# Reordering a hand-planned hybrid decoder block on eight cores: start, tile order, PSUM banks, GELU, mixer streams

## The chip, the cores and the metric

The kernel runs on all 8 cores of one Trainium2 chip, one sequence of the batch on each core. The cores exchange nothing. The metric is the time in device microseconds of the slowest core; the median of three executions stands for a kernel. TensorE (PE) does the matmuls, ScalarE (ACT) the table functions, VectorE (DVE) the elementwise work, and SyncE (SP) and GpSimd (POOL) issue the transfers.

## The reference, cut to what matters

```python
c_act = silu(c)                                  # (B, 1024)
sh1, sc1, gt1, sh2, ... = split(c_act @ w_mod + b_mod, 9)
ada = lambda x, g, sh, sc: rmsnorm(x, g) * (1 + sc) + sh
ffn = lambda h, wi, wo: (silu(gate) * up) @ wo   # gate, up = split(h @ wi); hidden 2816
x = x + 0.5 * gt1 * ffn(ada(x, g_ffn1, sh1, sc1), w_ffn1_in, w_ffn1_out)
u_val, u_gate, u_x, u_y = split(ada(x, g_mix, sh2, sc2) @ w_in, 4)
y_conv = silu(layernorm(conv31(u_val * sigmoid(u_gate))))
xr = conv4(u_x); r, i = sigmoid(block_diag(xr))  # 8 heads of 64
h_t = a_t * h_(t-1) + sqrt(1 - a_t^2) * i * xr   # a = exp(8 r log_sigmoid(lambda))
y_rnn = gelu(u_y) * h                            # gelu in its tanh form
x = x + gt2 * (concat(y_conv, y_rnn) @ w_out)
x = x + 0.5 * gt3 * ffn(ada(x, g_ffn2, sh3, sc3), w_ffn2_in, w_ffn2_out)
out = ada(x, g_final, f_shift, f_scale)          # x is (8, 4096, 1024)
```

## The kernel before, in words

The 4096 positions of a core are 8 tiles of 512, held with the channels on the partitions as 8 pieces of 128 x 512 in fp32. The FFN before the mixer (FFN1) runs over all tiles first, and the result of each tile goes to HBM (`x1_d`). Then the mixer and the second FFN (FFN2) run over tiles 0 to 7 in order, because the convolutions and the recurrence carry state from tile to tile.

**FFN** (`ffn`): weights come as 33 slabs of 512 KB in bf16 for a pass, 22 for the first matmul (gate and up of one hidden piece in a slab) and 11 for the second, through a ring of 5 slots (`fring`). A slab of the first kind costs 16 matmuls for a tile, each 128 x 128 by 128 x 512; a tile takes 528. In FFN1 two tiles share each slab: groups (0, 1), (2, 3), (4, 5), and then 6 and 7 alone. In the first group the slabs are read as fp32 from the inputs by a converting transfer on POOL's queue and written back as bf16 (`b1_d`) for the later groups. Gate goes through a Silu on ACT into `sgf`, then DVE multiplies by up (`evict`). The weights of the mixer (14 slabs) and of FFN2 (33) are converted from HBM to HBM by POOL during FFN1 (`casts`, `casts2`), at steps that `tick` counts.

**Conditioning**: 88 products with rows of `w_mod` (512 KB each) are made on DVE (`mod_gen`), with the transfers through the five mixer weight slots. The first 16 are scale and shift of the first norm, the next 8 its gate `gth1`; 64 are spread over the later pairs.

**Mixer**: `m_gen` normalizes a tile, starts the streams `r_gen` (recurrence; projections, GELU, gates, scan) and `c_gen` (convolutions as matmuls on the four shifted copies in `urep`, layer norm), waits for both, then does the output projection and the norm for FFN2, and only then goes on to the next tile. Its weights use two rings of 2 and 3 slots. `o_gen` makes the last norm and stores the output.

**The order of work** is made by a planner in the program itself. Each stream is a generator of operations with an estimated cost; `run_streams` always emits the operation that can start first by the estimate, less a bias of its stream (`b_f`, `b_m`). The result is one fixed program for each engine. Within an engine nothing overtakes: an operation whose semaphore is late holds up all behind it. PSUM has 8 banks of 128 x 512 fp32: 0 to 3 are the FFN's (`bankF`, two for each slab and tile), 4 to 7 the mixer's and the norms' (`bankM`). There are three activation buffers (`hpool`) and four `x` buffers, the fourth of which shares its space with the mixer's buffers, so that three are left from the mixer's start on. The flag `pairs` says that the three pairs are through.

In the trace all matmuls but the convolution's have line 422, ACT operations line 399, DVE operations lines 402 to 414, products of the conditioning line 570.

## Time and profile before

| | |
|---|---|
| median of three executions | 2485.97 us (2462.51, 2485.97, 2488.73) |
| profiled execution | 2488.86 us, span of its slowest core (core 0) 2487.3 us |
| spans of the other cores | 2482.9 us (core 1), 2455.7 to 2463.3 us (cores 2 to 7) |
| mean granted TensorE clock | 0.969 and 0.968 (cores 0 and 1), 0.980 to 0.981 (cores 2 to 7) |
| busy: PE, DVE, ACT | 92%, 45%, 39% of the span |
| HBM read, written | 431.05 MB, 75.50 MB |

The span runs from the first to the last instruction of core 0; 1.6 us of the profiled execution lie outside it. PE's rows are matmuls, PEld's the loads of the stationary operand, one for each matmul; of the matmul records some 2% are missing, of the loads none. The granted clock is that of TensorE, as a share of full speed.

### The profile page before, as it was taken

To read this page: it belongs to the slowest core of one execution; us is meant where nothing else is said; L and a number is where in the kernel's file an instruction comes from. 1 tells how busy PE (TensorE), PEld (TensorE's weight loads), DVE (VectorE), ACT (ScalarE), POOL (GpSimd) and SP (SyncE) were. 2 spreads that over 40 slices of the span, in tenths; PEclk is the share of its full clock that TensorE was granted. 3 is DMA by queue.
4 is the path that set the end of the run, shared out by engine and by line. 5 is a ranking of instruction groups with operands and counts; after the bars stand their busy time and mean duration, and the time that the engine had idled before them with its cause. 6 is when DMAs were issued, how large, how long until landed. Compare 5 with 4: busy or idle time off the path is not lost.

```text
span 2487.3 us, 33533 instructions; the slowest of 8 cores (2455.7 to 2487.3 us)
## 1 busy us (share of the span) xinstructions
PE 2284.9 (92%) x10906; PEld 1018.6 (41%) x11120; DVE 1125.8 (45%) x1805; ACT 976.4 (39%) x1472; POOL 89.7 (4%) x174
## 2 busy tenths in 40 slices
...
GB/s 249 187 185 160 174 254 182 170 168 263 225 191 168 258 166 178 246 168 174 216 163 152 214 163 169 202 166 191 180 172 200 155 180 212 141 188 141 151 178 93
DMA packets 126634, 459.62 MB, mean 185 GB/s; under 512 B 16912, under 2 KB 33680, under 8 KB 122640
## 3 DMA queue, kind: packets, MB, share of 16 engines
...
HBM read 431.05 MB, written 75.50 MB: 204 GB/s over the span
## 4 chain that ended last, share of the span: by engine, by line
PE 82%; ACT 6%; DMA 5%; issue 3%; DVE 3%; SPq 1%; DVEq 0%; ACTq 0%; POOL 0%; POOLq 0%
PE ps L422 80%; DMA sb_cs<-wmod 3%; ACT L399 2%; PE ps L931 2%; DMA sb_fs<-b 2%; ACT sb_sgf L399 1%; DVE sb_rstdm L406 1%; DVE sb_ntmp L402 1%; ACT sb_hb L399 1%; DVE sb_x L402 0%; ACT sb_mbuf L399 0%; DMA sb_cs<-bm 0%; ACT sb_rstdm L399 0%; SPq L921 0%; ACT sb_x L399 0%
## 5 line engine op out<-in xcount | busy, mean ns | idle before, releaser
L422 PE MATMUL ps<-sb_hb,sb_fs 128*128 128x512 bf16 x5519 | 1264.6, 387 | 83.1 <-ACT sb_sgf L399 31.7
L422 PEld LDWEIGHTS ps<-sb_hb,sb_fs 128*128 128x128 bf16 x5632 | 557.0, 99 | 777.9 <-issue 198.1
L422 PE MATMUL ps<-sb_hidA,sb_fs 128*128 128x512 bf16 x2245 | 511.7, 384 | 17.7 <-ACT sb_sgf L399 11.0
L399 ACT ACTIVATE sb_sgf<-ps 128x512 f32<-128x512 f32 x352 | 207.0, 590 | 541.3 <-PE ps L422 504.7
L406 DVE TENSOR_TENSOR sb_hidA<-ps,sb_sgf 128x512 bf16<-128x512 f32 x286 | 197.3, 691 | 409.3 <-PE ps L422 250.1
L422 PEld LDWEIGHTS ps<-sb_hidA,sb_fs 128*128 128x128 bf16 x2288 | 225.5, 99 | 290.7 <-issue 31.8
L399 ACT ACT_TABLE_LOAD x125 | 160.4, 1283 | 226.5 <-PE ps L422 210.4
L422 PE MATMUL ps<-sb_hb,sb_cs 128*128 128x512 bf16 x1006 | 233.3, 379 | 3.3 <-DMA sb_cs<-bm 2.3
L402 DVE SCALAR_TENSOR_TENSOR sb_x<-ps,sb_gth,sb_x 128x512 f32<-128x512 f32 x128 | 95.9, 750 | 223.3 <-PE ps L422 216.4
L402 DVE SCALAR_TENSOR_TENSOR sb_ntmp<-sb_x,sb_gs,sb_rstdm 128x512 f32<-128x512 f32 x192 | 137.1, 747 | 78.4 <-ACT sb_rstdm L399 67.5
L399 ACT ACTIVATE sb_hb<-sb_ntmp,sb_modv 128x512 bf16<-128x512 f32 x192 | 134.8, 719 | 94.3 <-DVE sb_ntmp L402 94.1
L399 ACT ACTIVATE sb_ntmp<-sb_x 128x512 f32<-128x512 f32 x168 | 103.8, 626 | 141.8 <-DVE sb_x L402 98.5
L422 PEld LDWEIGHTS ps<-sb_hb,sb_cs 128*128 128x128 bf16 x1024 | 100.1, 98 | 123.4 <-issue 3.0
L406 DVE TENSOR_TENSOR sb_rstdm<-sb_rstdm,sb_ntmp 128x512 f32<-128x512 f32 x144 | 99.3, 690 | 51.3 <-ACT sb_ntmp L399 45.5
L422 PE MATMUL ps<-sb_hidB,sb_fs 128*128 128x512 bf16 x518 | 118.7, 383 | 0.5
L422 PE MATMUL ps<-sb_hb,sb_rs 128*128 128x512 bf16 x499 | 116.0, 379 | 0.8
L406 DVE TENSOR_TENSOR sb_hidB<-ps,sb_sgf 128x512 bf16<-128x512 f32 x66 | 45.6, 692 | 149.7 <-PE ps L422 141.6
L391 POOL DMA_DIRECT2D y<-sb_x x64 | 34.7, 542 | 1222.7 <-ACT sb_x L399 739.5
L422 PEld LDWEIGHTS ps<-sb_hidB,sb_fs 128*128 128x128 bf16 x528 | 52.1, 99 | 63.8 <-issue 4.5
L402 DVE SCALAR_TENSOR_TENSOR sb_ub<-sb_sgm,ps 128x512 bf16<-128x512 f32 x32 | 21.9, 686 | 120.9 <-PE ps L422 120.9
L402 DVE SCALAR_TENSOR_TENSOR sb_xr<-sb_ux,sb_vecs,sb_xr 128x512 f32<-128x512 f32 x96 | 72.0, 750 | 8.5 <-DVE sb_xr L411 0.5
L422 PEld LDWEIGHTS ps<-sb_hb,sb_rs 128*128 128x128 bf16 x512 | 49.9, 98 | 60.7 <-issue 1.0
...
## 6 DMA issues: line engine op xcount, KB each, us to landing
...
```

Source lines behind the costliest of these rows:

```text
L391: return Op(eng, lambda h: [h.dma_start(out=out_ap, in_=in_ap)], reads, writes, dma=sem, nbytes=nbytes)
L399: return Op(ACT, lambda h: [h.activation(out=out, in_=in_, func=func, **kw)], reads, writes, cost, tset)
L402: return Op(DVE, lambda h: [h.scalar_tensor_tensor(out=out, in0=in0, scalar=scalar, in1=in1, op0=op0, op1=op1)], reads, writes, cost)
L406: return Op(DVE, lambda h: [h.tensor_tensor(out=out, in0=in0, in1=in1, op=op)], reads, writes, cost)
L422: out.append(h.matmul(ps[:, bank, :], lhsT=l, rhs=r, start=(first and k == 0), stop=(last and k == n - 1)))
L931: out.append(h.matmul(ps[32 * q:32 * q + 32, b, :], lhsT=sl[:, 8 * (c % 2) + r, 32 * q:32 * q + 32], rhs=urep[q][:, c % 2, 4 * r:4 * r + T ...
```

## The change

It has these parts.

1. Start: the 16 products that FFN1's norm needs are used in four waves of two pieces, so that the first matmuls go out piece by piece. The first weight slab is asked for after product 7 and the next ones after product 14, not all after product 16. The second tile's x is asked for after product 9. The two tiles of the first pair run as separate streams (`ffn_in`).
2. Tiles: the pairs are (2, 3), (4, 5), (0, 1). Tiles 0 and 1 stay in SBUF and are neither stored to nor read back from `x1_d`. The order is FFN1 of 6, FFN2 of 0, FFN1 of 7, FFN2 of 1 to 7. The casts of the FFN2 weights are all out before FFN2 of tile 0: 24 in the pairs and 9 in FFN1 of tile 6 (20 and 13 before, the 13 over tiles 6 and 7).
3. PSUM: one pool of 8 banks. The FFN may hold up to 6 if 2 stay free, the others up to 4 (`Share`).
4. GELU: Square on ACT, a DVE operation, Tanh on ACT, a DVE operation, in place of the Gelu function, one channel block at a time.
5. Mixer: the output projection and its norm are a stream of their own (`mb_gen`); the five weight slots are shared by three rings of at most two (`SRing`).
6. Planner: from product 17 on, a product is placed only when the planned PE time is 8 us past the planned arrival of its row. FFN's bias on ACT and DVE falls from 1.2 to 0.3. Each cast waits for the cast six before it, where it waited for none.

```diff
-    n_single = min(2, n_tiles - 2)
-    pairs = [(2 * p, 2 * p + 1) for p in range((n_tiles - n_single) // 2)]
-    singles = list(range(2 * len(pairs), n_tiles))
+    assert n_tiles == 8
+    pairs = [(2, 3), (4, 5), (0, 1)]
+    singles = [6, 7]
     groups = [list(p) for p in pairs] + [[t] for t in singles]
+    jobs = [(1, g) for g in groups[:4]] + [(2, [0]), (1, [7])] + [(2, [t]) for t in range(1, n_tiles)]
...
-        s_cast = [newsem(f"s_cast{k}") for k in range(4)]
-        bankF = Pool([0, 1, 2, 3], [[r] for r in r_bank])
-        bankM = Pool([4, 5, 6, 7], [[r] for r in r_bank])
+        s_cast = [newsem(f"s_cast{k}") for k in range(8)]
+        r_cast = RL(8)
+        banks = Pool(range(8), [[r] for r in r_bank])
+        class Share:
+            def __init__(self, base, spare, cap):
+                self.held = 0
+            def take(self, n):
+                if self.held + n > self.cap:
+                if self.held + n > self.base and len(banks.free) - n < self.spare:
+                    return None
+                got = banks.take(n)
+                if got is not None:
+                    self.held += n
+                return got
...
+        bankF = Share(4, 2, 6)
+        bankM = Share(4, 0, 4)
...
-        r_start = Res()
+        r_start = RL(2)
-        for g in range(len(groups)):
+        for g, (half, _) in enumerate(jobs):
             for s in range(NF1):
-                if g == 0:
-                    fplan.append(load_cast(w1_d[s], [r_start]))
+                if half == 2:
+                    fplan.append(load_bf(fslots, r_fs, s_fs, b2_d[s], r_b2[s]))
+                elif g == 0:
+                    fplan.append(load_cast(w1_d[s], [r_start[min(s, 1)]]))
                 else:
                     fplan.append(load_bf(fslots, r_fs, s_fs, b1_d[s], r_b1[s]))
...
+        fring.open = False
+        NCT = 6
...
+            for s in range(NMW):
+                (rplan if s < 4 else cplan if s < 10 else oplan).append(
+                    load_bf(rslots + cslots, r_rs + r_cs, s_rs + s_cs, bm_d[s], r_bm[s]))
+        wslots = rslots + cslots
...
+            def pump(self):
+                while wfree and self.issued < len(self.plan) and self.issued - self.freed < self.cap:
+                    wfree.sort(key=lambda i: (max(r_ws[i].tw, r_ws[i].tr), i))
+                    si = wfree.pop(0)
+                    self.slot[self.issued] = si
+                    self.plan[self.issued](si)
+                    self.issued += 1
...
+        def pump_w():
+            for ring in (cring, rring, oring):
+                ring.pump()
+
+        rring = SRing(rplan, 2)
+        cring = SRing(cplan, 2)
+        oring = SRing(oplan, 2)
...
-                k = ncast[0] % 4
+                k = 2 + ncast[0] % 6
                 ncast[0] += 1
-                core.emit(dma(PL, dst, src, [gate], [r_dst], s_cast[k], MB))
+                core.emit(dma(PL, dst, src, [gate], [r_dst, r_cast[k]], s_cast[k], MB))
...
+                if k >= 16:
+                    yield lambda: PE.clock > r_ms[k % NM].tw + 8.0 or fring.freed >= 3 * NF1 - 2
...
-                if k == 7 or k == 15:
-                    hf = 0 if k == 7 else 1
-                    yield addb(8 + 4 * hf, 12 + 4 * hf, r_gs1[hf])
-                    yield gsop(gs1, 8 + 4 * hf, 12 + 4 * hf, V_G1, r_gs1[hf])
-                    yield addb(4 * hf, 4 * hf + 4, r_sh1[hf])
-                if k == 15:
-                    flags.add("mod1")
+                if k < 16 and k % 4 == 3:
+                    j = k // 4
+                    yield addb(8 + 2 * j, 10 + 2 * j, r_gs1[j])
+                    yield gsop(gs1, 8 + 2 * j, 10 + 2 * j, V_G1, r_gs1[j])
+                    yield addb(2 * j, 2 * j + 2, r_sh1[j])
+                    flags.add(("mod1", j))
...
+                    if wave and fc % 2 == 0:
+                        yield flag(("mod1", fc // 2))
...
-                    allowed = None if len(g) == 2 else (0, 1, 2)
+                    allowed = None if gi < 2 else (0, 1, 2)
...
-                    if t >= 2:
+                    if gi >= 1:
                         yield fring.has(12)
-                    yield dma(PL, xs[si][:], x_d[t], [], r_x[si], s_x[si], 2 * MB)
+                    gate = []
+                    if t == groups[0][1]:
+                        yield flag("x1go")
+                        gate = [r_modr[order[8]]]
+                        yield lambda: r_modr[order[8]].w is not None
+                    yield dma(PL, xs[si][:], x_d[t], gate, r_x[si], s_x[si], 2 * MB)
...
+                    if first:
+                        flags.add(("h1", t))
+                    yield from apply(xs[si], r_x[si], hslot[t], gs1, sh1, r_gs1, r_sh1, wave=first)
+                    first = False
...
+        def ffn_in(j, t, gi, used, hflag, evict, phase1):
+            yield flag((hflag, t))
+            for cg in range(FC):
+                yield fring.has(cg)
+                hi = hslot[t]
+                got = yield lambda: bankF.take(2)
+                bg, bu = got
+                for half, b in ((0, bg), (8, bu)):
+                    if cg == 0:
+                        for kc in range(8):
+                            yield (lambda kc=kc: r_hb[hi][kc].w is not None)
+                            op = mm(b, [(sl[:, half + kc, :], hbs[hi][:, kc, :])], [r_sl, r_hb[hi][kc]], first=(kc == 0), last=(kc == 7))
+                            yield op
+                    else:
+                        op = mm(b, [(sl[:, half + kc, :], hbs[hi][:, kc, :]) for kc in range(8)], [r_sl] + r_hb[hi])
+                        yield op
+                used[cg] += 10
+                if used[cg] == 11 * gi:
+                    fring.done(cg)
+                    tick(op, phase1)
+                yield from evict([(bg, bu, j, cg)])
+            flags.add(("fin", j))
...
+            if base == 0:
+                used = [0] * FC
+                for j, t in enumerate(g):
+                    streams.append(Stream(f"F{j}", ffn_in(j, t, gi, used, hflag, evict, phase1), b_f))
+                for j in range(gi):
+                    yield flag(("fin", j))
+            else:
+                for t in g:
+                    yield flag((hflag, t))
+            for cg in range(0 if base else FC, FC):
...
-                w_in = min(NF1, max(0, 20 * (len(pairs) - 1) // 2))
+                w_in = 24
...
-                n2 = NF1 * len(singles)
-                bg.extend([(npair + (j + 0.5) / (NF1 - w_in) * n2 * 0.8, "w") for j in range(NF1 - w_in)])
+                bg.extend([(npair + (j + 0.5) / (NF1 - w_in) * NF1 * 0.6, "w") for j in range(NF1 - w_in)])
...
+            for gi, (half, g) in enumerate(jobs):
+                if half == 2:
+                    while casts2:
+                        emit_cast(casts2, tickres[0])
+                    t = g[0]
+                    yield from ffn([t], k, lambda t: xslot2[t], gth3, r_gth3, "h3", "x3c", None)
+                    k += NF1
+                    flags.add(("f2", t))
+                    continue
...
+                    if t < 2:
+                        xslot2[t] = si
+                        flags.add(("lx", t))
+                        continue
...
-            while casts2:
-                emit_cast(casts2, tickres[0])
-            for t in range(n_tiles):
-                yield from ffn([t], k, lambda t: xslot2[t], gth3, r_gth3, "h3", "x3c", None)
-                k += NF1
-                flags.add(("f2", t))
...
-            for t in range(n_tiles):
+            for t in range(2, n_tiles):
                 yield flag(("x1", t))
+                if t < 6:
+                    yield flag(("xl", 7))
...
-            got = yield lambda: bankM.take(3)
-            b0, b1, b2 = got
-            yield proj(b0, slA, r_slA, 0, hi)
-            yield proj(b1, slA, r_slA, 1, hi)
-            yield proj(b2, slB, r_slB, 0, hi)
-            g_act = lambda c, b: act(gy[:, c, :], ps[:, b, :], AF.Gelu_apprx_tanh, [r_bank[b]], [r_gy[c]], tset="G", cost=0.6)
-            yield [g_act(0, b0), proj(b0, slB, r_slB, 1, hi), g_act(1, b1), g_act(2, b2), g_act(3, b0)]
...
+            for c in range(4):
+                got = yield lambda: bankM.take(1)
+                yield proj(b, sl, r_sl, c % 2, hi)
+                q = c % 2
+                yield act(abuf[q][:], ps[:, b, :], AF.Square, [r_bank[b]], [r_ab[q]])
+                yield stt(abuf[q][:], abuf[q][:], 1.0 / 0.044715, ps[:, b, :], ALU.add, ALU.mult, [r_bank[b]], [r_ab[q]], 0.69)
+                yield act(abuf[q][:], abuf[q][:], AF.Tanh, [], [r_ab[q]], scale=math.sqrt(2.0 / math.pi) * 0.044715, tset="S")
+                yield stt(gy[:, c, :], abuf[q][:], 1.0, ps[:, b, :], ALU.add, ALU.mult, [r_ab[q], r_bank[b]], [r_gy[c]], 0.69)
+                bankM.give(b)
...
-                    yield tt(hbs[hi][:, 4 + c, :], mbuf[q][:], gy[:, c, :], ALU.mult, [r_mb[q], r_gy[c]], [r_hb[hi][4 + c]], 0.67)
+                    yield stt(hbs[hi][:, 4 + c, :], mbuf[q][:], 0.5, gy[:, c, :], ALU.mult, ALU.mult, [r_mb[q], r_gy[c]], [r_hb[hi][4 + c]], 0.75)
...
+            streams.append(Stream("MB", mb_gen(), b_m))
...
+                if i > 0:
+                    yield lambda: ("R", i - 1) in flags and ("C", i - 1) in flags
                 streams.append(Stream(f"R{i}", r_gen(i, hi), b_m))
                 streams.append(Stream(f"C{i}", c_gen(i, hi), b_m))
...
+        def mb_gen():
+            for i in range(n_tiles):
                 yield lambda: ("R", i) in flags and ("C", i) in flags
-                k0 = NCT * i + 6
...
         def head_gen():
+            for j, kk in ((0, 6), (1, 13)):
+                yield lambda: r_modr[order[kk]].w is not None
+                r_start[j].w = r_modr[order[kk]].w
+                r_start[j].tw = r_modr[order[kk]].tw
+                if j == 0:
+                    fring.pump(1)
+                    flags.add("x1go")
+                    yield flag(("xl", groups[0][1]))
+            fring.open = True
+            fring.pump()
+            yield lambda: ticks[0] > 0
...
-        b_f = {"pe": 0.0, "act": 1.2, "dve": 1.2, "sp": 0.0, "pool": 0.0}
+
+        b_f = {"pe": 0.0, "act": 0.3, "dve": 0.3, "sp": 0.0, "pool": 0.0}
```

## Rows read from the trace of the kernel before

**Rows 1.** The page: busy time, share of the span and instructions of each engine.

```profile
PE 2284.9 (92%) x10906; PEld 1018.6 (41%) x11120; DVE 1125.8 (45%) x1805; ACT 976.4 (39%) x1472; POOL 89.7 (4%) x174
```

**Rows 2.** Windows of core 0: stretch, length, busy time (instructions) by engine, clock, DMA.

```profile
0.00:75.00 75.00, 8.38 (x26) 3.06 (x27) 42.35 (x75) 28.97 (x43) 5.12 (x13) 0.99 0.85 229
75.00:265.00 190.00, 189.05 (x859) 85.95 (x876) 45.79 (x70) 27.34 (x46) 15.38 (x29) 0.99 0.86 189
265.00:291.00 26.00, 18.66 (x85) 8.29 (x86) 17.89 (x26) 15.96 (x24) 0.53 (x1) 0.96 0.70 162
291.00:455.00 164.00, 162.70 (x608) 67.49 (x621) 57.46 (x88) 41.73 (x65) 6.62 (x13) 0.81 0.80 199
565.00:610.00 45.00, 32.95 (x144) 14.43 (x145) 12.67 (x20) 6.06 (x9) 3.14 (x6) 0.89 1.00 257
800.00:860.00 60.00, 32.78 (x134) 13.94 (x136) 5.58 (x11) 3.58 (x6) 2.70 (x5) 0.77 0.87 259
860.00:960.00 100.00, 91.16 (x451) 40.26 (x459) 43.08 (x68) 54.82 (x83) 1.97 (x4) 0.97 0.64 172
1100.00:2350.00 1250.00, 1202.65 (x6090) 538.20 (x6207) 662.04 (x1069) 644.10 (x959) 29.86 (x55) 0.99 0.54 176
2350.00:2487.00 137.00, 110.63 (x503) 49.77 (x511) 39.02 (x57) 37.44 (x57) 8.65 (x16) 0.93 0.41 139
```

**Rows 3.** Windows of the stretch 310 to 454 on core 2, columns as above.

```profile
310.00:454.00 144.00, 138.87 (x637) 62.33 (x635) 57.07 (x89) 37.80 (x61) 6.57 (x13) 0.99 0.94 238
```

**Rows 4.** Waits of TensorE, whole span: waiter, awaited, total us, times, longest.

```profile
PE ps L422 <- DVE sb_sqb L406: 71.0, 6, 40.7
PE ps L422 <- ACT sb_sgf L399: 42.7, 29, 3.7
PE ps L422 <- DMA sb_fs<-b: 29.4, 3, 22.6
```

**Rows 5.** Waits of TensorE from 1000 to 2350 us.

```profile
PE ps L422 <- ACT sb_sgf L399: 33.9, 24, 3.7
```

**Rows 6.** Groups of instructions by line: count, busy us, mean ns, idle before.

```profile
L931 PE MATMUL ps<-sb_urep,sb_cs 128*32 128x512 bf16 x1024 | 61.1, 380 | 0.5 <-issue 0.5
...
L399 ACT ACT_TABLE_LOAD x125 | 160.4, 1283 | 226.5 <-PE ps L422 210.4 <-DMA sb_cb<-cb 6.5 <-DVE sb_varb L410 3.3
...
L402 DVE SCALAR_TENSOR_TENSOR sb_ub<-sb_sgm,ps 128x512 bf16<-128x512 f32 x32 | 21.9, 686 | 120.9 <-PE ps L422 120.9
```

**Rows 7.** Timeline of the start: start us, length, engine, operation, wait before it.

```profile
49.02 2.65 POOL L391 DMA_DIRECT2D sb_fs<-w  x5 [22.07 <-DVE sb_modv L406]
...
63.54 5.33 PE L422 MATMUL ps<-sb_hb,sb_fs 128*128 128x512 bf16 x16
...
72.92 1.43 PE L422 MATMUL ps<-sb_hb,sb_fs 128*128 128x512 bf16 x5 [4.04 <-ACT sb_hb L399]
```

**Rows 8.** DMA queue of the GpSimd issues, 75 to 265 us: packets, MB, share.

```profile
q0 software_dynamic: 3880, 17.32, 56.8%
```

**Rows 9.** Timeline from 594 us.

```profile
594.50 1.23 DVE L570 SCALAR_TENSOR_TENSOR sb_junk<-sb_rs,sb_cb 128x1024 bf16<-128x1024 f32 x1 [16.10 <-DMA sb_rs<-wmod]
...
596.49 5.08 PE L422 MATMUL ps<-sb_hb,sb_fs 128*128 128x512 bf16 x16 [10.32 <-DVE sb_hidB L406]
```

**Rows 10.** TensorE timeline at 855 us.

```profile
854.99 5.31 PE L422 MATMUL ps<-sb_hb,sb_fs 128*128 128x512 bf16 x15 [22.56 <-DMA sb_fs<-b]
```

**Rows 11.** Timeline of one mixer burst, 1131 to 1134 us.

```profile
1131.42 1.28 ACT L399 ACT_TABLE_LOAD   x1
...
1133.46 3.15 PE L422 MATMUL ps<-sb_hidA,sb_fs 128*128 128x512 bf16 x7 [3.68 <-ACT sb_sgf L399]
```

**Rows 12.** TensorE timeline of tile 0 in the mixer, 899 to 1049 us.

```profile
899.98 0.38 PE L422 MATMUL ps<-sb_sqb,sb_ones 128*128 128x512 bf16 x1
...
1019.29 7.07 PE L422 MATMUL ps<-sb_hb,sb_cs 128*128 128x512 bf16 x31
...
1048.64 0.38 PE L422 MATMUL ps<-sb_sqb,sb_ones 128*128 128x512 bf16 x1
```

105 lines of the change are left out of this document (56 added, 49 removed).

## The prediction

> **What bounds the kernel now.** I read the page first: TensorE is busy 92% of the span, the other engines under half [rows 1]. So the question is what TensorE waits for, and what its clock was. The windows give it by stretch: weight loads in a stretch (none are missing, unlike the matmul records) times the price of one matmul is what TensorE had to do there, and the rest is loss. The price comes from the undisturbed stretch 75 to 265 us: 189.05 / 876 = 0.2158 us [rows 2]. A convolution matmul runs beside three others and costs 61.1 / 1024 = 0.060 us [rows 6]. The whole work is 11120 loads, 1024 of them the convolution's: 10096 x 0.2158 + 61 = 2240 us. The span is 2487, so 247 us are lost, and the change can only win from these. By stretch [rows 2]:
>
> - Start, 0 to 75: 27 x 0.2158 = 6 us of work, 69 lost.
> - 265 to 291: 86 loads, 18.6 of 26, 7.4 lost.
> - 291 to 455: 621 loads, 134 of 164, 30 lost. TensorE was busy, but at a granted clock of 0.81, between its two levels of 1.2 and 2.4 GHz.
> - 565 to 610: 145 loads, 31.3 of 45, 13.7 lost.
> - 800 to 860: 136 loads, 29.3 of 60, 30.7 lost.
> - 860 to 960: 459 loads with 64 of the convolution (85.2 + 3.8), 11 lost.
> - 1100 to 2350, the mixer with FFN2: 6207 loads with 896 of the convolution, 1146 + 53 of 1250, 51 lost, or 7 for each of seven tiles.
> - 2350 to 2487: 511 loads, 110.3 of 137, 26.7 lost. This is the last norm and the output.
>
> That makes 239; the rest lies in stretches not shown. Next come the waits that end last there. At the start it is the norm's sum (`sqb`), 71.0 us over the span, which stands ahead of the first weights' matmuls in TensorE's queue [rows 4]. At 594 a conditioning product on DVE had waited 16.1 us for its row, and the FFN's multiply behind it held TensorE for 10.3 [rows 9]. At 855 a weight slab was late by 22.6 us, most of the 29.4 us that TensorE waits for weights in all [rows 4, 10]. In the mixer stage it is the Silu: 33.9 of the span's 42.7 us, in 24 waits of at most 3.7 [rows 4, 5].
>
> **The change part by part.** The sum is made on the profiled execution, 2488.9 us, 1.6 over its span and 2.9 above the median of the runs.
>
> *Start.* Today the first five weight casts are asked for at 49.0, after product 16; 16 matmuls run from 63.5, and at 72.9 the steady stream begins [rows 7]. The 16 early ones are worth 3.5 us, so the start counts as 69.4. The changed order holds back the second x (2 MB) and brings the first slab (1 MB as fp32) forward. Up to product 16 about as many bytes must land as now, so product 16 stays near 48 us. But the norm of the first tile is then done to three quarters, and its first 16 matmuls end near 52. From there slabs set the pace. A cast costs, by the queue's share, 0.568 x 190 us = 108 us for 17.3 MB [rows 8], 6.2 us/MB, or 3.3 us for 0.52 MB written; one write-back adds about half of that, near 5 us in all. The first tile alone would take 3.45, so it does some 4 slabs by 69 us while the second tile is normalized (about 17 us: from 49.0 to 72.9 the kernel makes the second half of one norm and a whole one). 4 x 3.45 = 14, so the start counts as 69 - 14 = 55 at worst, 49 at best. I take 52, a gain of 17, bounds 5 and 25. The converted gate weights are no longer in POOL's queue ahead of the casts; that costs nothing, they are first needed in the mixer.
>
> *Product rows placed late.* The wait at 594 came from a row that was planned to be there. With 8 us of planned slack a miss of 16.1 shrinks to 8, of which the FFN's two pairs in flight hide most. Gain 10 of 13.7, bounds 0 and 13.7. Behind the product on DVE stand only the FFN's multiplies, which is why it matters.
>
> *Tiles 0 and 1 stay.* At 808 us two x stores, two x loads (2 MB each), five mixer slabs and the FFN's slabs went out together. The 8 MB of x leave that place: nothing is stored after the pair (0, 1), and tile 6 was loaded long before. What remains there is 2.5 MB of mixer slabs and the FFN's own, plus 9 casts in 20 slab steps of 3.45 us, 9 x 3.3 = 30 us of DMA time in 69. I count the wait of 22.6 and most of the other 6.8 in that group as gone (27), and 2 us of the slow clock after it: 29 of the 41.7 lost from 800 to 960, bounds 8 and 38. The new wait of each cast is for one six steps earlier, over 40 us back, so POOL's queue (x stores and loads behind it) does not feel it. FFN2 of tile 0 now has only FFN1 of tile 6 as cover, not of 6 and 7. Tile 0's mixer took from its norm at 900 to the second norm at 1048.6, so 149 us, plus some 8 before and 10 after: 167 [rows 12]. Cover: 528 x 0.2158 = 114 of FFN1, 52 of its own matmuls, and the projections of tile 1, 27, which the second mixer stream releases. That is 193 against 167, so nothing waits; if that cover is gone, up to 27 us come back, once.
>
> *PSUM and the mixer streams.* The 3.7 us wait at 1133 shows the pattern: a burst of Exp and Ln with two table loads stands ahead of the Silu, and TensorE has used both bank pairs [rows 11]. A third pair is 3.45 us more, about this wait. But it is given only while two banks stay free, and the FFN's lower bias lets more mixer work go ahead. I take half of the 33.9: 17, bounds 34 and a loss (below).
>
> *GELU.* It adds to each tile 4 ACT and 8 DVE operations of 0.69 (the DVE operation that reads PSUM, [rows 6]): 5.5 us of DVE for a tile whose DVE is about half busy [rows 2], and removes two table loads of 1.28 [rows 6], which pays for the added ACT work (4 x 0.6). On TensorE's path this is nothing; if DVE were late for the FFN's multiply, it would show as the slower rival.
>
> *Unchanged:* the tail of 26.7, the 7.4 at 265, and the slow stretch, which I leave at 30 - 4 = 26.
>
> Sum: 17 + 10 + 29 + 17 = 73; 2488.9 - 73 = **2416 us**.
>
> **The clock.** From 291 to 455 core 0 ran at 0.81, and 162.7 / 621 = 0.262 us a matmul; core 2, on the same die and with the same work, was granted 0.99 at that time [rows 2, 3]. From 75 to 265, as dense, core 0 had 0.99 too. So the density alone does not bring it, and three of the four times of before lie within 3 us (2486 to 2489), the fourth 24 lower. The Trainium skill ("TensorE: Matmul & The Clock Gate", Part 1) says that a whole die goes to 13/16 of the clock once three of its cores run dense matmuls, and stays there while the load lasts. That would speak against filling TensorE's gaps; the level agrees with the 0.81 here, the extent does not.
>
> **The rivals.**
>
> - *The slow stretch stays away* (as in the one low time): 2416 - 26 = 2390. For it: only two of eight cores show it. Against: most times include it.
> - *The DMA load only moves.* The first tile runs ahead and keeps ring slots, so the start gains 5, not 17; the 9 casts crowd FFN1 of tile 6 and half of the 27 us return: 2416 + 12 + 14 = 2442. For it: a DMA share of 0.86 while slabs are cast, and 0.87 at 800 [rows 2].
> - *The third bank pair is never granted,* because mixer and norms hold their four whenever it matters; the change then doesn't do what it says, and the mixer stage keeps its 51: 2433.
> - *Slower: the lower FFN bias.* Each of 22 evictions a tile passes ACT and DVE, at 0.9 us less of an advantage on each. With two bank pairs TensorE waits as soon as an eviction is more than some 2 us late (3.45 less two operations of about 0.69). If a quarter of the evictions cross that line by the 1.8 us and a little more, it is 11 us a tile, 88 in all, with no gain in the mixer stage: 2433 + 88 = 2521. It decides from the point where the Silu's waits pass some 100 us in all. For it: the Silu is already the largest wait of that stage [rows 5]. Against: ACT and DVE are about half idle there [rows 2].
> - *The clock falls to 0.81 for the whole run:* 10096 x 0.262 + 61 = 2706, and the 174 us of losses left: 2880. By the skill's rule this would be the normal case; the rows give it almost no weight.
>
> **How the numbers follow.** Forecast 2416 (2395 to 2440): 0.45. Slow stretch absent: 0.22. DMA load only moves: 0.13. Banks not granted: 0.08. Slower: 0.08. Clock: 0.02. The rest, 0.02, is no change. A measurement of this kernel tells about 1%, 25 us, from no change, so faster means under 2461: all of the second case, nearly all of the first (0.43), and most of the DMA and bank cases (0.09 and 0.07), 0.81 in all. Slower is 0.08 + 0.02 = 0.10, and 0.09 is left for no change. For 8 in 10 the range runs from 2370 (slow stretch absent and the mixer stage better than half) to 2468 (the DMA case with the cover of tile 0 partly gone).
>
> **What would show it.** In the changed profile the steady stream of matmuls should begin near 52 to 55 us, with gaps before the first slabs; no wait of TensorE for a slab over 5 us near the change to single tiles; no DVE product that waits over 10 us; Silu waits under 20 us in the mixer stage; no Gelu in ACT's groups and some 16 table loads fewer. It is wrong if TensorE waits before FFN2 of tile 0, if the Silu's waits grow, or if the clock's slow stretch gets longer or moves to cores that now lack it.

## The result, and the profile after

The changed kernel takes 2457.18 us in the median against 2483.88 us of the kernel before, in runs on the same chip; the ratio of comparable runs is 0.9892, 95% interval 0.9857 to 0.9927. So it is faster by 1.1%, some 27 us, where 73 were forecast. In some executions of any kernel one die runs at a lower granted clock, 0.81 to 0.82 in the longest of the changed kernel (2841 us), and takes up to some 16% longer; the times below are of executions without that. The profiled execution took 2438.95 us.

From the page of the changed kernel: busy time by engine, the table loads, the traffic.

```profile
PE 2271.8 (93%) x11120; PEld 1013.5 (42%) x11120; DVE 1160.2 (48%) x1875; ACT 961.9 (39%) x1483; POOL 87.1 (4%) x170
...
HBM read 426.85 MB, written 71.30 MB: 204 GB/s over the span
...
L424 ACT ACT_TABLE_LOAD x104 | 133.4, 1283 | 211.6 <-PE ps L447 188.3
```

The matmuls are the same 11120, the two kept tiles save 4.2 MB of reads and of writes, and 21 table loads are gone. So the question is again what TensorE waits for. Windows of its slowest core, columns as in [rows 2]:

```profile
0.00:75.00 75.00, 14.25 (x33) 4.40 (x34) 38.02 (x75) 26.59 (x38) 4.06 (x11) 1.00 0.88 226
75.00:265.00 190.00, 183.50 (x839) 82.62 (x838) 69.14 (x104) 56.16 (x89) 15.83 (x30) 0.98 0.80 191
265.00:291.00 26.00, 26.00 (x123) 11.76 (x121) 3.75 (x5) 0.00 (x0) 1.05 (x2) 1.00 0.58 129
291.00:455.00 164.00, 155.13 (x706) 69.50 (x705) 57.29 (x88) 38.05 (x61) 7.57 (x15) 0.98 0.88 224
565.00:610.00 45.00, 26.86 (x115) 11.59 (x114) 8.18 (x13) 4.18 (x7) 1.55 (x3) 0.77 0.99 254
800.00:860.00 60.00, 53.51 (x239) 23.45 (x237) 30.19 (x46) 36.95 (x58) 1.94 (x4) 0.94 0.75 198
860.00:960.00 100.00, 88.66 (x493) 38.87 (x492) 52.32 (x91) 39.33 (x61) 2.43 (x5) 0.95 0.64 182
1100.00:2350.00 1250.00, 1234.27 (x6238) 551.53 (x6237) 678.80 (x1091) 617.88 (x950) 34.01 (x63) 0.99 0.54 179
```

The prediction's method (length less loads at 0.2158 us, the convolution's at 0.060) turns each row into a loss. 800 to 860: 60 - 237 x 0.2158 = 9, where it was 31. 1100 to 2350, with 768 convolution matmuls in it: 1250 - 5469 x 0.2158 - 46 = 24, where it was 51. 565 to 610 went the other way: 45 - 114 x 0.2158 = 20, where it was 13.7. The start only moved its loss: 68 up to 75 us and 9 more up to 265, together what the 69 and the 7.4 at 265 were before. From 291 to 455 the loss is 12 of the 30, at a granted clock of 0.98: the stretch at 0.81 is not in this execution.

Waits of TensorE on that core, columns as in [rows 4]:

```profile
PE ps L447 <- DMA sb_fs<-b: 47.7, 7, 18.1
PE ps L447 <- ACT sb_hb L424: 26.9, 3, 13.1
PE ps L447 <- DVE sb_modv L431: 26.9, 1, 26.9
...
PE ps L447 <- DMA sb_cs<-bm: 10.9, 5, 4.5
PE ps L447 <- DVE sb_sqb L431: 9.2, 2, 6.5
PE ps L447 <- ACT sb_sgf L424: 3.7, 3, 2.4
```

The Silu has gone from 42.7 to 3.7 us; weight slabs (`sb_fs`, and `sb_cs` for the mixer) make 59 us, where `sb_fs` had 29.4 [rows 4] and `sb_cs` 2.3. The cores also differ more than before: 2413.6 to 2437.4 us here, 2455.7 to 2463.3 on the six cores of before that had no 0.81 stretch. Their mean fell by 34 us (2459 to 2425), the slowest of them by only 26.

The same loss by stretch of the span (from and to, in us), as a mean over all eight cores, for the kernels below (us; the before row's second column holds the 0.81 stretch of two cores). Weight loads, convolution matmuls and lengths are those of the windows of each core. Each edited kernel is planned anew, so stretches that an edit is not about move too; the two profiles of the changed kernel differ by up to 5 us in a column.

| kernel | 0-300 | 300-540 | 540-650 | 650-790 | 790-900 | 900-1060 | 1060-2300 |
|---|---|---|---|---|---|---|---|
| before | 80.7 | 12.3 | 11.9 | 0 | 35.6 | 8.0 | 49.4 |
| changed | 74.4 | 8.3 | 20.1 | 0 | 14.8 | 16.1 | 23.8 |
| changed, second profile | 75.3 | 7.6 | 19.4 | 0 | 15.5 | 16.2 | 28.7 |
| old start | 80.6 | 9.7 | 20.0 | 1.1 | 13.3 | 19.6 | 28.2 |
| fixed banks | 82.1 | 8.1 | 27.7 | 2.7 | 12.0 | 20.9 | 108.2 |
| bias 1.2 | 79.2 | 9.6 | 19.2 | 0 | 10.1 | 26.2 | 45.5 |
| mixer in one stream | 74.6 | 9.2 | 20.5 | 0 | 12.6 | 38.2 | 87.8 |
| old tile order | 74.5 | 4.1 | 15.9 | 0 | 35.3 | 16.2 | 32.2 |
| write-back later | 77.3 | 8.7 | 20.4 | 0.4 | 15.0 | 18.2 | 24.0 |
| write-back and second x later | 65.4 | 6.8 | 19.0 | 0 | 20.1 | 12.1 | 26.6 |
| x loads later | 74.7 | 6.3 | 6.6 | 0 | 18.6 | 11.1 | 24.3 |
| quiet steps | 74.4 | 7.4 | 0 | 5.2 | 21.5 | 17.7 | 25.6 |
| all casts in pairs | 74.8 | 13.0 | 24.5 | 0.1 | 0.3 | 16.2 | 26.8 |
| copies by GpSimd | 75.0 | 7.4 | 21.1 | 0 | 5.9 | 10.3 | 4.8 |
| copies by GpSimd, old tile order | 75.0 | 5.4 | 15.2 | 0 | 34.4 | 9.3 | 5.5 |
| copies and x loads | 73.9 | 6.7 | 7.6 | 0 | 5.1 | 10.5 | 6.1 |
| all edits | 66.4 | 3.8 | 0.3 | 10.7 | 10.6 | 12.8 | 4.7 |
| before with shared banks | 80.2 | 4.6 | 15.3 | 0 | 34.7 | 4.8 | 14.0 |
| before, copies by GpSimd | 79.9 | 7.7 | 10.6 | 0 | 35.2 | 8.2 | 45.6 |

**Four places in the changed trace.** The start, timeline as in [rows 7], TensorE, then SyncE, then DVE and POOL:

```profile
39.08 1.87 PE L447 MATMUL ps<-sb_hb,sb_fs 128*128 128x512 bf16 x4 [11.64 <-DMA sb_fs<-w]
54.07 1.25 PE L447 MATMUL ps<-sb_hb,sb_fs 128*128 128x512 bf16 x2 [13.12 <-ACT sb_hb L424]
61.60 4.66 PE L447 MATMUL ps<-sb_hb,sb_fs 128*128 128x512 bf16 x10 [6.29 <-ACT sb_hb L424]
...
38.91 0.33 SPq L416 DMA_DIRECT2D b<-sb_fs  x1
39.39 0.38 SPq L416 DMA_DIRECT2D sb_rs<-wmod  x1
39.92 1.72 SPq L416 DMA_DIRECT2D sb_cs<-wmod  x3
...
50.67 1.23 DVE L634 SCALAR_TENSOR_TENSOR sb_junk<-sb_rs,sb_cb 128x1024 bf16<-128x1024 f32 x1 [11.89 <-DMA sb_rs<-wmod]
...
58.20 1.23 DVE L634 SCALAR_TENSOR_TENSOR sb_junk<-sb_rs,sb_cb 128x1024 bf16<-128x1024 f32 x1
...
36.65 0.53 POOL L416 DMA_DIRECT2D sb_x<-x  x1 [3.79 <-DVE sb_junk L634]
57.30 2.12 POOL L416 DMA_DIRECT2D sb_fs<-w  x4 [20.13 <-DVE sb_junk L634]
```

The first slab comes early and its first matmuls run at 39, as planned. But the write-back of that slab stands in SyncE's queue ahead of the rows for products 12 to 16 and must wait for the slab to land: the rows go out from 39.4, though their slots were free from 32 on. They then share the transfers with the second x, asked for at 36.65. Product 12, which stood still until 50.67, holds the third wave, product 16 ends at 59.4 (the DVE line at 58.20), and casts 2 to 5 are asked for at 57.3, 8 us later than before.

The change from the second to the third pair:

```profile
574.64 1.23 DVE L634 SCALAR_TENSOR_TENSOR sb_junk<-sb_rs,sb_cb 128x1024 bf16<-128x1024 f32 x1 [6.69 <-DMA sb_rs<-wmod]
584.18 1.23 DVE L634 SCALAR_TENSOR_TENSOR sb_junk<-sb_cs,sb_cb 128x1024 bf16<-128x1024 f32 x1 [7.70 <-DMA sb_cs<-wmod]
...
585.97 8.93 SPq L416 DMA_DIRECT2D sb_fs<-b  x1
599.03 6.18 PE L447 MATMUL ps<-sb_hb,sb_fs 128*128 128x512 bf16 x18 [18.14 <-DMA sb_fs<-b]
```

The products still wait 6.7 and 7.7 us for their rows, but what TensorE waits for last is a weight slab, with the DMA engines at 0.99 in the window above.

FFN1 of tile 6 with the mixer of tile 0, and the end of that cover:

```profile
883.01 19.20 SPq L1034 DMA_DIRECT2D sb_urep<-sb_ub  x16
902.36 5.25 SPq L416 DMA_DIRECT2D sb_fs<-b  x5
909.30 3.15 PE L447 MATMUL ps<-sb_hb,sb_fs 128*128 128x512 bf16 x7 [10.78 <-DMA sb_fs<-b]
...
1023.11 3.15 PE L447 MATMUL ps<-sb_hb,sb_fs 128*128 128x512 bf16 x7 [7.48 <-ACT sb_hb L424]
```

SyncE needs 19.2 us to issue the 16 transfers of one spread copy (`urep`), and five slabs for the FFN stand behind them; TensorE then waits 10.8 us for one. The last line is TensorE before FFN2 of tile 0. A piece of the later mixer:

```profile
1396.17 11.64 SPq L1034 DMA_DIRECT2D sb_urep<-sb_ub  x16
1407.95 0.96 SPq L416 DMA_DIRECT2D sb_cs<-bm  x2
...
1414.53 5.89 PE L447 MATMUL ps<-sb_hb,sb_cs 128*128 128x512 bf16 x16 [4.50 <-DMA sb_cs<-bm]
```

The same queue, now ahead of a mixer slab.

### The profile page after: what moved, and what is told of

Its sections match the earlier page's. It is cut to its first block, busy times and chain, and to the rows that moved or that the text cites. A ratio compares the mean times of both kernels' runs of the same rounds, so it can differ in the third digit from the quotient of the medians.

```text
span 2437.4 us, 33956 instructions; the slowest of 8 cores (2413.6 to 2437.4 us)
## 1 busy us (share of the span) xinstructions
PE 2271.8 (93%) x11120; PEld 1013.5 (42%) x11120; DVE 1160.2 (48%) x1875; ACT 961.9 (39%) x1483; POOL 87.1 (4%) x170
## 4 chain that ended last, share of the span: by engine, by line
PE 84%; DMA 7%; SPq 3%; issue 1%; DVE 1%; ACT 1%; DVEq 0%; ACTq 0%; POOL 0%; POOLq 0%
PE ps L447 82%; DMA sb_fs<-b 5%; SPq L1034 3%; PE ps L1044 2%; DMA sb_cs<-bm 1%; DMA sb_cs<-wmod 1%; DMA sb_x<-x 1%; DVE sb_rstdm L431 0%; DMA sb_fs<-w 0%; ACT L424 0%; DVE sb_junk L634 0%; ACT sb_hb L424 0%; ACT sb_x L424 0%; DVE sb_ntmp L427 0%; SPq L416 0%
## 5 line engine op out<-in xcount | busy, mean ns | idle before, releaser
L447 PE MATMUL ps<-sb_hb,sb_fs 128*128 128x512 bf16 x5632 | 1250.2, 383 | 86.3 <-DMA sb_fs<-b 43.8
L447 PE MATMUL ps<-sb_hb,sb_cs 128*128 128x512 bf16 x992 | 230.7, 383 | 12.3 <-DMA sb_cs<-bm 10.9
L447 PE MATMUL ps<-sb_hb,sb_rs 128*128 128x512 bf16 x544 | 128.2, 379 | 0.0
L431 DVE TENSOR_TENSOR sb_hidB<-ps,sb_sgf 128x512 bf16<-128x512 f32 x66 | 45.6, 691 | 123.6 <-PE ps L447 110.2
L427 DVE SCALAR_TENSOR_TENSOR sb_x<-ps,sb_modv,sb_x 128x512 f32<-128x512 f32 x64 | 47.8, 747 | 54.5 <-PE ps L447 54.5
## 6 DMA issues: line engine op xcount, KB each, us to landing
sb_x<-x POOLq DMA_DIRECT2D x14, 2048.0 KB, 11.9
sb_urep<-sb_ub SPq DMA_DIRECT2D x256, 67.5 KB, 2.2
```

The lines of the kernel that those rows point to most:

```text
L427: return Op(DVE, lambda h: [h.scalar_tensor_tensor(out=out, in0=in0, scalar=scalar, in1=in1, op0=op0, op1=op1)], reads, writes, cost)
L431: return Op(DVE, lambda h: [h.tensor_tensor(out=out, in0=in0, in1=in1, op=op)], reads, writes, cost)
L447: out.append(h.matmul(ps[:, bank, :], lhsT=l, rhs=r, start=(first and k == 0), stop=(last and k == n - 1)))
```

## The experiments

**Parts undone, one at a time, in the changed kernel.** First the old start: norm in one wave, all first casts after product 16, second x at once, the first pair not in separate streams.

```diff
-            if base == 0:
+            if False:
...
-                    yield from apply(xs[si], r_x[si], hslot[t], gs1, sh1, r_gs1, r_sh1, wave=first)
+                        yield flag(("mod1", 3))
+                    yield from apply(xs[si], r_x[si], hslot[t], gs1, sh1, r_gs1, r_sh1)
```

> The changed kernel with its start put back: all weight casts after product 16, both x asked for at once, one norm wait for all 16 products, the first pair's two tiles in one stream. Theory 1 (the new start gains nothing, since the first weight's write-back and the second x hold up the rows): what TensorE loses up to 265 us stays within 5 us of the changed kernel's 73 to 77, and the time within 5 us. Rival (the new start does gain the forecast 17 us and something later takes them back): the loss up to 265 us rises by 12 to 17 us, and the time with it.

2458.1 and 2458.5 us. The loss to 300 us is 80.6 against 74.4: the new start is worth 6 us there, between the two theories (the times differ by more, 18, with 900 to 2300 some 8 worse as well).

The fixed sets of four banks:

```diff
-        bankF = Share(4, 2, 6)
-        bankM = Share(4, 0, 4)
+        bankF = Pool([0, 1, 2, 3], [[r] for r in r_bank])
+        bankM = Pool([4, 5, 6, 7], [[r] for r in r_bank])
```

> The changed kernel with two fixed sets of four PSUM banks again. Theory 1 (the third bank pair is what removed the waits for the Silu): TensorE's waits for the Silu go from 3.7 us back to 25 to 40, and the loss between 1100 and 2300 us from about 24 to 45 or 50; the time rises by 20 to 25 us. Rival (the order of the mixer's streams or the missing table loads did it): the Silu waits stay under 15 us and the time within 8 us.

2544.8 to 2554.2 us, ratio to before 1.0321 (1.0287 to 1.0356). TensorE's waits for the Silu:

```profile
PE ps L447 <- ACT sb_sgf L424: 76.5, 26, 9.3
```

The longest is 9.3 us, where it was 3.7 before [rows 4]: without the third pair the other parts lose 84 us in the mixer stage (1060 to 2300), where some 25 were expected. On this core the waits there are 49 us for the Silu and 31 for weight slabs.

FFN's bias as before:

```diff
-        b_f = {"pe": 0.0, "act": 0.3, "dve": 0.3, "sp": 0.0, "pool": 0.0}
+        b_f = {"pe": 0.0, "act": 1.2, "dve": 1.2, "sp": 0.0, "pool": 0.0}
```

> The changed kernel with the FFN's bias on ACT and DVE at 1.2 again. Theory 1 (with three bank pairs an eviction may be late, so the bias matters little): Silu waits and time stay as in the changed kernel, within 6 us. Rival (the lower bias lets the mixer finish sooner and is part of the gain): the mixer of tile 0 ends later, the wait before FFN2 of tile 0 grows from 7.5 us to 15 or more, and the time rises by 8 us or more.

2470.6 to 2477.6 us, 1.0019 (1.0007 to 1.0031). The lower bias is no loss but a gain of some 30 us in this order: with 1.2 the norm's pieces come later (47.5 us of TensorE's waits are for `sb_hb`, 26.9 without the edit). That is the rival's time, but not its place: the wait before FFN2 of tile 0 is 9.4 us, not 15, and 13.7 are waited late in the mixer stage, where the changed kernel waits for none.

The mixer goes on to the next tile only when the norm of the last is done:

```diff
+                if i > 0:
+                    yield flag(("h3", i - 1))
                 streams.append(Stream(f"R{i}", r_gen(i, hi), b_m))
```

> The changed kernel with the mixer in one stream again: a tile's norm starts only when the tile before has gone through its output projection and second norm. Theory 1 (TensorE has FFN work at all times in the mixer stage, so the second stream gives nothing there, but it releases work of tile 1 while tile 0 ends): the loss from 1100 us on stays within 5 us, and the wait before FFN2 of tile 0 grows by 10 to 20 us. Rival (the two streams are the gain of the mixer stage): the loss between 1100 and 2300 us rises by 15 us or more.

2536.8 to 2542.7 us, 1.0283 (1.0259 to 1.0306); 64 us more in the mixer stage: the rival. TensorE's waits there are 32 us for `sb_hb`, 15 for the norm's sum and 22 for weight slabs (`sb_hb` makes 58.9 in the whole span). The kernel before did without a second stream; whether the single FFN1 tile as cover or the low bias makes it needed here was not tested.

The old order of tiles: pairs (0, 1), (2, 3), (4, 5), all FFN1 before FFN2, every tile stored and loaded.

```diff
-    pairs = [(2, 3), (4, 5), (0, 1)]
+    pairs = [(0, 1), (2, 3), (4, 5)]
-    jobs = [(1, g) for g in groups[:4]] + [(2, [0]), (1, [7])] + [(2, [t]) for t in range(1, n_tiles)]
+    jobs = [(1, g) for g in groups] + [(2, [t]) for t in range(n_tiles)]
```

> The changed kernel with the old tile order: pairs (0, 1), (2, 3), (4, 5), then FFN1 of 6 and 7, all x stored and read back, casts as before. Theory 1 (keeping tiles 0 and 1 takes the wait at the change to single tiles away, but gives back some 20 us near 909 and before FFN2 of tile 0): the wait for slabs near 830 us is 20 us or more again, the waits near 909 and before FFN2 of tile 0 are gone; time within 12 us of the changed kernel. Rival (the order is worth the forecast 29 us): time 20 us or more above the changed kernel.

2446.8 to 2457.1 us, 0.9931 (0.9897 to 0.9965). The slab wait is back:

```profile
830.54 9.67 PE L447 MATMUL ps<-sb_hb,sb_fs 128*128 128x512 bf16 x34 [25.90 <-DMA sb_fs<-b]
```

790 to 900 loses 35.3 as before, but the whole is only some 15 us slower than the changed kernel, between the two theories. 900 to 1060 still loses 16.2, by other waits (7.0 and 4.3 us on core 0), so the loss there cannot be put down to keeping tiles 0 and 1.

The Gelu function in place of Square and Tanh:

```diff
-                yield act(abuf[q][:], abuf[q][:], AF.Tanh, [], [r_ab[q]], scale=math.sqrt(2.0 / math.pi) * 0.044715, tset="S")
+            g_act = lambda c, b: act(gy[:, c, :], ps[:, b, :], AF.Gelu_apprx_tanh, [r_bank[b]], [r_gy[c]], tset="G", cost=0.6)
```

> The changed kernel with the Gelu function again. Theory 1 (as forecast, GELU costs and gives nothing on TensorE's path, since three bank pairs hide two table loads a tile): time and Silu waits within 8 us of the changed kernel. Rival (the Gelu's three banks and table loads would take the FFN's third pair away): Silu waits over 20 us and time 20 us more.

One time, 2441.3 us, so within 4 us of the changed kernel's best; no interval. In the profile the mixer stage lost 39 us on cores 4 to 7 (two of the others had a lower granted clock, 0.96), against 23 and 28 there in the two profiles of the changed kernel, and each of the four waited 6.8 us for the FFN's multiply and 4.0 for the Silu. So 10 to 16 us of the mixer stage's gain may be tanh's; it stays open.

**The changed kernel profiled again,** to see how far one profile can be trusted.

> The changed kernel as it is, on the chip of the next three runs, as their control. Expected: the profile's waits again (some 12 us for the first slab, 13 and 6 us for the norm at the start, a weight wait near 599 us of 10 to 18, one near 909 of 10, one before FFN2 of tile 0 of 7), time 1% under the kernel before.

2437.4 to 2450.1 us, 0.9881 (0.9847 to 0.9915), with the same waits at 595, 910 and 1023.

**What holds TensorE up, taken away one at a time.** The write-back of a first-pass slab waits for the slab's second use:

```diff
-                if used[cg] == 0:
+                if used[cg] > 0:
                     write_back(cg)
```

> The changed kernel, but in the first pair a slab is written back when the second tile uses it, not the first. Theory 1 (the write-back of slab 0 waits in SyncE's queue for its own load and holds the rows of products 12 to 16 behind it, from 32 to 39 us): those rows go out 3 to 7 us earlier, product 16 ends 3 to 6 us earlier than at 59, and so does the start of the steady stream; time 3 to 6 us less. Rival (the rows are late because the second x and the first slab share the transfers with them, whatever their issue): product 16 ends within 2 us of 59.

2443.5 to 2448.5 us, 0.9912 (0.9886 to 0.9938). The rows now go out by 38.4 and product 16 ends at 55.3, 4 us earlier, as theory 1 had it; but later slabs wait (4.2 us at 95) and the time gains nothing. SyncE's order alone is not it. So the second x too was held back, until product 13, and only the first write-back moved:

```diff
-                        gate = [r_modr[order[8]]]
-                        yield lambda: r_modr[order[8]].w is not None
+                        gate = [r_modr[order[12]]]
+                        yield lambda: r_modr[order[12]].w is not None
...
-                if used[cg] == 0:
+                if used[cg] == 0 and cg > 0:
+                    if cg == 1:
+                        write_back(0)
                     write_back(cg)
```

> The changed kernel with two gates of the start moved: the second x (2 MB) is held back until product 13 instead of product 9 was made, and the write-back of the first slab waits for the slab's second use, so that it no longer stands ahead of the later product rows in SyncE's queue. With the write-back alone moved, product 16 ended at 55 us instead of 59, and the slabs after it were late. Theory A (at the start the rows compete with the second x for the transfers, and SyncE's order is only a part): product 16 ends near 50 us, but the second tile's norm starts later by about what the 2 MB take, some 6 us, so the loss from 0 to 300 us stays within 4 us of the 77 of the changed kernel: 2440, a ratio of 0.988 to the kernel before. Theory B (the early weights can pay as forecast when the rows come through): the loss from 0 to 300 falls by 8 to 13 us, 2428 to 2432.

2425.8 to 2451.7 us, 0.9872 (0.9831 to 0.9913). The timeline of the start, SyncE, POOL, TensorE:

```profile
32.49 4.68 SPq L416 DMA_DIRECT2D sb_cs<-wmod  x3
38.19 0.33 SPq L416 DMA_DIRECT2D sb_rs<-wmod  x1
...
45.67 0.53 POOL L416 DMA_DIRECT2D sb_x<-x  x1 [13.48 <-DVE sb_junk L634]
47.01 2.12 POOL L416 DMA_DIRECT2D sb_fs<-w  x4 [0.80 <-DVE sb_junk L634]
...
51.93 4.50 PE L447 MATMUL ps<-sb_hb,sb_fs 128*128 128x512 bf16 x10 [6.42 <-ACT sb_hb L424]
```

Product 16 ends at 49.7, the other casts are asked for at 47, and the loss to 300 us falls to 65.4: theory B, the early weights pay. In the time this hardly shows, since the three times lie 26 us apart.

The x of the third pair and of tile 6 is loaded from the middle of the pair before:

```diff
-                        yield fring.has(12)
+                        yield fring.has(12 if gi == 1 else NF1 * (gi - 1) + 18)
```

> The changed kernel, but the x of the third pair and of tile 6 are loaded from the middle of the pair before on, not as soon as a buffer is free, which is at the change of pairs. Theory 1 (at each change of pairs more bytes are asked for than the weights' lead of five slabs can wait out): the waits for slabs near 358 to 372 us (9 us) go, and that near 599 us falls by about 8 us, 2 MB at 260 GB/s; time 8 to 17 us less. Rival (the wait comes from SyncE's queue, where a row waits for its slot ahead of a slab): the wait near 599 stays within 3 us.

2424.0 to 2429.6 us, 0.9839 (0.981 to 0.9868). 540 to 650 loses 6.6 instead of 20.1. From the other side, the x loads stay and no product rows or casts go out in the steps around that change of pairs:

```diff
-                bg.extend([(f * npair * 0.93, kind) for f, kind in seq])
+                bg.extend([(f * 58 if f < 0.5 else 40 + (f - 0.5) * 44, kind) for f, kind in seq])
```

> The changed kernel, but between steps 29 and 40 of the second and third pair, around the change of pairs near 565 us, no conditioning rows and no casts are planned; they stand closer together before and after. Theory 1 (bytes, as above): some 4 MB of rows and 5 casts leave the crowded stretch, the wait near 599 falls to under 4 us, time 8 to 15 us less. Rival (the x stores and loads alone are too much): the wait falls by less than 5 us.

2429.7 to 2432.0 us, 0.9852 (0.9826 to 0.9878). The loss there is 0, with 5 back from 650 to 790. The x is issued by GpSimd, the rows by SyncE. Taking away either frees the slab, so the wait at 599 is transfers in one place, not one queue.

All 33 casts of FFN2's weights in the pairs, none in FFN1 of tile 6:

```diff
-                w_in = 24
+                w_in = 33
```

> The changed kernel with all 33 casts of FFN2's weights in the second and third pair, none in FFN1 of tile 6 (24 and 9 in the changed kernel). Theory 1 (the casts fill the transfers in FFN1 of tile 6, SyncE's 16 issues for the shifted copies take 19 us instead of 10, and the slabs behind them are late): the 16 issues near 883 us take about 10 us, the wait near 909 falls from 10 us to under 3; the wait near 599 grows by some us; time 0 to 8 us less. Rival (the 16 issues alone hold up the slabs): the wait near 909 stays over 6 us.

2431.4 to 2436.3 us, 0.9854 (0.9788 to 0.992).

```profile
888.45 10.03 SPq L1034 DMA_DIRECT2D sb_urep<-sb_ub  x16
```

Without the casts SyncE's 16 issues take 10.0 us instead of 19.2, and 790 to 900 loses nothing; 9 us of it come back in the pairs.

The 16 transfers of a spread copy are issued by GpSimd:

```diff
-            return Op(SP, fn, [r_ub[2 * h2], r_ub[2 * h2 + 1]], [r_urep], dma=s_ur, nbytes=128 * 8 * WU * 2, ndma=16)
+            return Op(PL, fn, [r_ub[2 * h2], r_ub[2 * h2 + 1]], [r_urep], dma=s_ur, nbytes=128 * 8 * WU * 2, ndma=16)
```

> The changed kernel with the 16 transfers of the shifted copies issued by GpSimd, not SyncE. Theory 1 (in SyncE's queue the FFN's slabs stand behind them): the wait near 909 us goes, and the later weight waits in the mixer stage too; time 8 to 15 us less, unless the copies now stand behind casts that wait for TensorE in GpSimd's queue, which would show as a longer wait before FFN2 of tile 0. Rival (the slabs are late because of the bytes, whatever the queue): the wait near 909 stays over 6 us.

2400.6 to 2409.4 us, 0.973 (0.9675 to 0.9785): theory 1, with more than twice its gain. POOL's timeline at the place of 883, the slab waits of the whole span, and the transfers of the copies (number, size, median us from issue to landing) in the changed kernel and here:

```profile
882.96 8.52 POOL L1034 DMA_DIRECT2D sb_urep<-sb_ub  x16 [12.34 <-PE ps L447]
```

```profile
PE ps L447 <- DMA sb_fs<-b: 24.9, 4, 17.5
```

```profile
sb_urep<-sb_ub SPq DMA_DIRECT2D x256, 67.5 KB, 2.2
sb_urep<-sb_ub POOLq DMA_DIRECT2D x256, 67.5 KB, 4.2
```

One line is worth 36 us, more than the whole change. The table shows where: 9 from 790 to 900, 6 to 1060, 19 in the mixer stage; the wait of 10.8 us at 909 is 0.5. The bytes are the same, and the copies did not get cheaper: they land later, and the packets of the two large queues take 66% of the DMA engines' time where they took 62%. What changed in TensorE's favour is what stands behind the issues.

**Does it add up?** The old tile order with GpSimd's issues:

> The changed kernel with the old order of tiles (stored, loaded again, FFN1 of 6 and 7 together before the first FFN2) and GpSimd issuing the spread copies. With GpSimd's issues alone the changed kernel took 2401 to 2409; with the old order alone 2447 to 2457, against 2440. Theory A (keeping tiles 0 and 1 is worth what was forecast, 29 us, once SyncE's queue no longer takes half of it back at 909): 2425 to 2438 here, with a wait for a slab of some 25 us near 830 and nothing lost at 909. Theory B (it is worth the 7 to 10 us that undoing it alone showed): 2408 to 2418.

2417.9 to 2422.8 us, 0.9822 (0.9798 to 0.9845), between the two theories. Against GpSimd's issues alone 790 to 900 gains 28.5 by the new order, what was forecast; 8 of it are lost again from 300 to 650, so the time gains only 17 to 20.

> The changed kernel with two holders removed together: the 16 transfers of each spread copy are issued by GpSimd (alone 2401 to 2409), and x of the third pair and of tile 6 is loaded from the middle of the pair before (alone 2424 to 2430). Theory A (the two delays lie in different stretches and don't meet): the gains add, 36 + 13 = 49 from 2440, so 2388 to 2394; the loss from 540 to 650 us is 5 to 8, the one from 900 on as with GpSimd's issues alone. Theory B (DMA transfers are the bound and any load that moves comes back elsewhere): 2400 or more, with new waits for slabs between 420 and 540 or at 820.

2391.4 to 2399.8 us, 0.9715 (0.9696 to 0.9733): between the theories: of the 13 us expected from the second edit 5 to 9 show in the time, 15 in the mean of the cores (2389.2 to 2374.3). In the profiled execution the slowest core is 15 us above that mean.

> The changed kernel with all the edits together: spread copies issued by GpSimd, x of the later pairs loaded from the middle of the pair before, no product rows and weight casts in the steps around the change from the second to the third pair, the second x held back until product 13 and the first write-back at the second use of its slab. Theory A (queue positions set what the change left, and each delay is its own): 2440 - 36 - 13 - 3 to 8 for the quiet steps (the loss from 540 to 650 falls from 6 to 0) - 0 to 8 for the start, so 2375 to 2388, a ratio of 0.963 to 0.968 if the kernel before is at 2466. Theory B (DMA load only moves): the casts taken out of the quiet steps crowd the later ones, new waits for slabs of 5 us and more stand between 650 and 900, and the time is no lower than 2395.

2381.1 to 2384.9 us, 0.9653 (0.9638 to 0.9668), the fastest kernel here. As to its time, theory A. As to the mechanism, half of theory B: the start gains 7.5 and 540 to 650 another 7, but the casts taken from the quiet steps cost 10.7 from 650 to 790 and 5.5 from 790 to 900. The mean over the cores is that of the kernel with two edits (2374.0 against 2374.3); only the slowest core came nearer to it.

```profile
PE 2263.0 (95%) x11120; PEld 1012.5 (43%) x11120; DVE 1161.3 (49%) x1875; ACT 962.5 (40%) x1483; POOL 224.5 (9%) x426
...
PE ps L447 <- DMA sb_fs<-b: 9.4, 3, 3.5
```

**In the kernel before.** Only the spread copies on GpSimd (the same line):

> The kernel before with one line changed: the 16 transfers of each spread copy are issued by GpSimd and not by SyncE. Theory A (SyncE's queue is the holder only in the changed order, where a slab for the next pair stands behind it and where the shared banks have taken the Silu's waits away): the kernel before gains little, 0 to 8 us, since its Silu waits of 43 us stay. Theory B (the mixer stage loses by SyncE's issues in either kernel): the gain is 20 to 36 us as in the changed kernel, and part of the Silu's waits go with it.

2459.1 to 2465.9 us, 0.9978 (0.9965 to 0.9991), so 5 us: theory A. Only the shared banks (class `Share` and the two pools of the change, bias 1.2, one stream):

> The kernel before with one thing added: the eight PSUM banks shared between FFN and mixer by the changed kernel's rule. The FFN's bias stays at 1.2 and the mixer in one stream. The changed kernel without the sharing was 3% slower than the kernel before, so the banks matter; the question is whether they pay alone. Theory A (the third pair of banks by itself takes the Silu's waits away): Silu waits fall from 43 to under 10 us, and the time by 20 to 30 us, to 2435 to 2445, a ratio of 0.988 to 0.992. Theory B (sharing, lower bias and two streams only work together: a third FFN pair takes banks from the mixer, whose single stream then falls behind): Silu waits fall, but waits before FFN2 for the mixer take their place, and the ratio is 0.997 or more.

2430.0 and 2439.2 us, where before took 2463.3 to 2465.6 on that chip; two comparable times give no interval. Waits of TensorE:

```profile
PE ps L445 <- DVE sb_sqb L429: 76.3, 8, 40.6
PE ps L445 <- DMA sb_fs<-b: 40.5, 4, 26.7
```

No Silu wait stands among them, and the mixer stage loses 14.0 instead of 49.4: theory A, at its upper end. By these two times the banks alone bring what the whole change brings.

## Why the prediction was half right

The direction and the list of losses held; the sum was too large by 46 us. The step that failed is the same in three of its four terms: each counted the wait or the bytes that leave a place, but not which transfer would be late there next, nor in what order one queue could send for them. Read by their places, these terms, 17, 10 and 29, measured 6, -8 and 13; the fourth, 17, measured 26. That makes 37 in the mean over the cores. The slowest core, which sets the time, gained 26; why the cores lie further apart than before is open.

The slow stretch was kept in the forecast and is absent from the changed profile, so it is luck that the profiled 2439 us lie inside the stated range. It is no effect of the change: most runs of before in the experiments lack it (2461 to 2476 us), and in four of the changed kernel's fourteen times two cores have it again (mean clock 0.965 to 0.969, 2461 to 2469 us). The 50 us between the two profiled executions are about half the change and half this stretch (22 on core 0: 291 to 455 and just after). Without it, to judge by the times, before takes 2462 to 2468 us and the changed kernel 2439 to 2454, so the change is worth some 23.

Term by term, in means over the cores:

- *Start, forecast 17, measured 6.* The step that failed: "Up to product 16 about as many bytes must land as now, so product 16 stays near 48 us". It ended at 59.4. The bytes were counted, not the order in which SyncE could send for them, nor that the second x was let go before the last rows. With both moved, 15.3, near the forecast.
- *Product rows placed late, forecast 10, measured -8.* The row's miss did shrink (waits of 6.7 and 7.7 for DVE), but I gave no answer to "what is late next". It was a weight slab, and [rows 2] had it to read: a DMA share of 1.00 from 565 to 610. Loads moved or thinned out there brought 13 and 20. About 4 of the 8 go with the new order of tiles (the old one loses 15.9 there); the late placing itself was not undone alone.
- *Tiles 0 and 1 stay, forecast 29, measured 21 and then -8.* The wait at 855 went as put. What I did not follow is the queue that the FFN's slabs now share with the spread copies of tile 0: in FFN1 of tile 6, beside nine casts, 16 issues took 19.2 us. Without them on SyncE the step is worth 28.5 where it was put. The -8 from 900 on is not shown to be this part's: with the old order the changed kernel loses the same 16.2 there, and with GpSimd's issues 9 or 10 in either order. The cover of tile 0 (193 against 167, "so nothing waits") was wrong as well: TensorE waits 7.5 us at 1023, the prediction's own sign of being wrong, and 5.7 to 7.5 in the three variants with other holders removed (all casts in pairs, copies by GpSimd, copies and x loads). With the mixer going ahead into tile 1, the cover is shared with that stream's work on ACT and DVE, which I had not counted; this reading was not tested.
- *PSUM and mixer, forecast 17, measured 26.* Mechanism right (undoing the third pair brought the Silu's waits back), size off: in the kernel before the banks alone are worth 35 in this stage, and the changed kernel with GpSimd's issues gains 45, of which SyncE's queue holds 19 back. The old reading, one burst of two table loads per wait, gave the right place.
- *GELU, forecast 0:* in the time no gain shows that one run could tell; in the mixer stage up to 16 us may be its own.

Of the rivals, *banks never granted* and *the lower bias* fell, the second by the opposite sign. *The DMA load only moves* came nearest. Its sizes were right, 5 for the start and half of the 27 us returned, and its 2442 is near the profiled 2439, though as with the forecast only because the slow stretch was absent. Its reasons were right in part: casts in FFN1 of tile 6 do stretch SyncE's issues from 10 to 19 us, and thinning one place out crowded another twice; but the start was late by its rows, not by ring slots. And most of the missing gain was held not by bytes: the same bytes issued by another engine gave 36 us. The granted clock was 0.98 to 1.00 in the dense stretches of the changed profile. So the rule of the Trainium skill ("TensorE: Matmul & The Clock Gate", Part 1) did not come true in the execution from which the terms are read.
